# Output projection of an encoder layer: which of its eight tiles are computed by token halves

### What is the reference?

```python
D_MODEL, SEQ, N_META, DEPTH = 1024, 512, 16, 1
DN_ALPHA = (2.0 * DEPTH) ** 0.25

def swiglu(h, w_gate, w_up, w_down):
    return (jax.nn.silu(h @ w_gate) * (h @ w_up)) @ w_down

def reference(...):
    h = layer_norm(jnp.concatenate([meta, x], axis=1), ln_in_g, ln_in_b)
    h = layer_norm(DN_ALPHA * h + 0.5 * swiglu(h, ffn1...), ffn1_ln_g[0], ffn1_ln_b[0])
    # token_mixer ends in  concat([o_att, o_gla]) @ w_out   (1024 x 1024)
    h = layer_norm(DN_ALPHA * h + token_mixer(h, w_in[0], ..., w_out[0]), mix_ln_g[0], mix_ln_b[0])
    h = layer_norm(DN_ALPHA * h + 0.5 * swiglu(h, ffn2...), ffn2_ln_g[0], ffn2_ln_b[0])
    return h[:, N_META:]
```

### What does the change do?

Tiles 2 and 3 are computed over all tokens, as 0 and 1 are; only tiles 4 to 7 go by halves. On TensorE the sum of squares of the first half (`square_sums(2, 0)`) comes after the last half tile; before, it stood inside tile 5 of the second half. On ScalarE the high part of the second gate and up weight is written before the squares of the layer norm. On VectorE the calls are put in another order: the low part of the first gate and up weight (`out_weight_lo(4)`) comes before the residual of tile 4, that of the second (`out_weight_lo(5)`) after the fold of the squares and before the residual of tile 5's second half.

```diff
-FULL = {1: N_FULL, 2: 2, 3: N_FULL}
+FULL = {1: N_FULL, 2: 4, 3: N_FULL}
...
             out_part(1, False)
+            for n in range(2, FULL[2]):
+                out_part(n, True)
+                out_part(n, False)
             for n in range(FULL[2], KD - 1):
                 out_half(n, 0)
             out_half(KD - 1, 0, (6, lambda: sum_tiles(2, 0)))
-            out_half(2, 1, (4, lambda: mean(2, 0)))
-            out_half(3, 1)
-            out_half(4, 1)
-            out_half(5, 1, (3, lambda: square_sums(2, 0)))
+            out_half(4, 1, (4, lambda: mean(2, 0)))
+            out_half(5, 1)
             out_half(6, 1)
             out_half(7, 1, (6, lambda: sum_tiles(2, 1)))
+            square_sums(2, 0)
             ffn(1)
...
             split_hi(GU[1], GU[1] % 2, GU_COLS)
+            act.wait_ge(res_ready, RES[2] + 4)
+            split_hi(GU[1] + 1, (GU[1] + 1) % 2, GU_COLS)
             layer_norm_squares(2, 0)
-            act.wait_ge(res_ready, RES[2] + 4 + KD - FULL[2])
-            split_hi(GU[1] + 1, (GU[1] + 1) % 2, GU_COLS)
             layer_norm_rest(2, 0)
...
             out_weight_scale(3)
-            out_residual(2, 0)
             out_weight_lo(3)
-            out_residual(3, 0)
+            out_residual(2)
             out_max(4)
+            out_weight_scale(4)
+            out_residual(3)
+            out_weight_lo(4)
             out_residual(4, 0)
-            out_weight_scale(4)
+            out_max(5)
             out_residual(5, 0)
-            out_max(5)
+            out_weight_scale(5)
             out_residual(6, 0)
             out_residual(7, 0)
             centre(2, 0)
-            out_residual(2, 1)
-            out_residual(3, 1)
-            out_weight_scale(5)
+            out_residual(4, 1)
             fold_squares(2)
-            out_residual(4, 1)
-            out_weight_lo(4)
+            out_weight_lo(5)
             out_residual(5, 1)
+            out_residual(6, 1)
             half_rstd(2, 0)
-            out_residual(6, 1)
-            half_norm(2, 0, 0, 4)
             out_residual(7, 1)
-            half_norm(2, 0, 4, KD)
-            out_weight_lo(5)
+            half_norm(2, 0, 0, KD)
             centre(2, 1)
```

### Where does the old version spend its time?

How to read it: one execution, slowest core, us unless ns; L and a number is a source line. 1 busy time by engine, 2 the same in 40 slices (tenths; PEclk the granted TensorE clock), 3 DMA queues, 4 the chain that set the end, 5 groups by cost and what they waited for, 6 DMA issues and landing times.

```text
span 1052.5 us, 17156 instructions
## 1 busy us (share of the span) xinstructions
PE 989.1 (94%) x7001; PEld 682.7 (65%) x7001; DVE 736.3 (70%) x1259; ACT 392.1 (37%) x531; POOL 43.9 (4%) x96
## 2 busy tenths in 40 slices
PE   2999999999999999999996989989999999999995
PEld 1888888888788886875564436764444444434584
DVE  6765665678897665777568777876666667889544
ACT  5422222233433245763334652552222224342214
POOL 0000000000020000000000010000000000011000
PEclk9999999999999999999998889999999999999999
DMA  5222323223334300121111003113323232334002
GB/s 207 91 100 80 120 80 112 87 80 141 120 111 156 121 1 1 54 69 58 63 41 41 1 1 120 41 51 110 110 89 119 80 120 80 131 107 170 34 1 81
DMA packets 24967, 88.87 MB, mean 84 GB/s; under 512 B 3035, under 2 KB 5427, under 8 KB 24915
## 3 DMA queue, kind: packets, MB, share of 16 engines
q1 hardware_dynamic: 23904, 87.17, 23.7%
q10 hardware_dynamic: 1011, 0.99, 0.3%
HBM read 86.05 MB, written 2.10 MB: 84 GB/s over the span
## 4 chain that ended last, share of the span: by engine, by line
PE 69%; DVE 19%; ACT 7%; issue 3%; DMA 1%; POOL 0%; ACTq 0%; SPq 0%; DVEq 0%
PE PS L586 34%; PE PS L630 8%; PE PS L635 6%; PE PS L715 6%; PE PS L632 4%; DVE cmax L1566 4%; DVE wsp L1588 4%; ACT wsp L1158 2%; PE PS L693 1%; PE PS L996 1%; ACT H L1152 1%; DVE big L1702 1%; PE PS L838 1%; PE PS L543 1%; PE PS L978 1%
## 5 line engine op out<-in xcount | busy, mean ns | idle before, releaser
L586 PE MATMUL PS<-xs,wsp 128*128 128x264 f16 (+1 forms) x3072 | 449.3, 309 | 4.5 <-DVE wsp L1588 3.8
L586 PEld LDWEIGHTS PS<-xs,wsp 128*128 128x128 f16 x3072 | 300.6, 98 | 152.3 <-issue 4.6
L1158 ACT ACTIVATE wsp<-stage,wscale 128x2048 f16<-128x2048 f32 (+2 forms) x58 | 118.9, 2049 | 226.4 <-DVE wscale L1552 204.6
L1566 DVE TENSOR_REDUCE cmax<-stage 128x1 f32<-128x2048 f32 (+2 forms) x73 | 179.7, 2462 | 7.6 <-DMA stage<-in_w_out 3.7
L1588 DVE SCALAR_TENSOR_TENSOR wsp<-stage,wscale,wsp 128x2048 f16<-128x2048 f32 (+2 forms) x58 | 139.7, 2409 | 62.5 <-ACT wsp L1158 62.5
L630 PE MATMUL PS<-big,arena 128*128 128x264 f16 (+1 forms) x792 | 89.4, 274 | 0.0
L630 PEld LDWEIGHTS PS<-big,arena 128*128 128x128 f16 x792 | 77.5, 98 | 11.5
L1165 ACT ACTIVATE tmp_a<-PS,oscale 128x528 f32<-128x528 f32 (+1 forms) x44 | 30.5, 694 | 135.5 <-PE PS L586 132.9
L1600 DVE SCALAR_TENSOR_TENSOR big<-PS,oscale,tmp_a 128x528 f32 (+3 forms) x44 | 33.4, 758 | 66.5 <-ACT tmp_a L1165 66.3
L2305 POOL PARTITION_ALL_REDUCE call<-cmax x73 | 40.4, 553 | 919.2 <-DVE cmax L1566 919.2
L635 PE MATMUL PS<-big,wsp 128*128 128x264 f16 x660 | 74.9, 276 | 1.3 <-DVE big L1702 1.3
(11 more groups left out here) (233 smaller groups left out, 962.0 us busy)
## 6 DMA issues: line engine op xcount, KB each, us to landing
stage<-in_gate SPq DMA_DIRECT2D x44, 512.0 KB, 3.7
stage<-in_up SPq DMA_DIRECT2D x44, 512.0 KB, 4.5
stage<-in_down SPq DMA_DIRECT2D x32, 704.0 KB, 5.2
stage<-in_w_in SPq DMA_DIRECT2D x16, 512.0 KB, 4.2
stage<-in_w_out SPq DMA_DIRECT2D x8, 512.0 KB, 4.2
X<-in_x SPq DMA_DIRECT2D x4, 512.0 KB, 6.4
out_T<-H SPq DMA_DIRECT2D x16, 128.0 KB, 1.7
stage<-in_w_in SPq DMA_DIRECT2D x2, 576.0 KB, 4.8
```

What stands on the lines that cost most here:

```text
L586: return nc.tensor.matmul(dst, w, x, start=k == 0 and wp + xp == 0, stop=k == KD - 1 and xp == 1)
L1158: nc.scalar.activation(wsp[:, slot, 0, 0:cols], stage[:, slot, 0:cols], ACT.Copy, scale=wscale[:, slot:slot + 1]).then_inc(w_hi, 1)
L1566: nc.vector.tensor_reduce(cmax[:, one], stage[:, slot, 0:cols], AX.X, ALU.max, apply_absolute_value=True).then_inc(w_max, 1)
```

### How fast was the old version?

| what | before |
|---|---|
| median of 3 runs | 1053.86 us |
| the profiled execution, its own time | 1054.32 us |
| its span in the profile | 1052.5 us |
| TensorE busy with matmuls | 989.1 us (94%) |
| VectorE busy | 736.3 us (70%) |
| ScalarE busy | 392.1 us (37%) |
| first matmul of tile 2 of the projection | 639.34 us |
| first gate and up matmul of the second block | 675.19 us |
| the same for the second half of the tokens | 694.65 us |
| products from here on without a wait (hidden tile 2) | 708.29 us |

### Faster or slower?

The kernel now needs 0.61% more time.

The changed kernel takes 1062.92 us (median of 3 runs, 1060.99 to 1063.26) against 1053.86 us before. The ratio on record is 1.0061 with a 95% interval from 1.0039 to 1.0083: slower, clear of the noise, by under 1%. The two medians alone give 1.0086, so the size is less certain than the direction. The median lies 0.1 us above the upper end of the forecast range. The profiled execution took 1060.99 us.

The account below looks back on a forecast made before the run. TensorE was taken as the bound. Step by step the first product came 7.8 us later; less the 1.7 us weight wait, with small losses, about 6.7 us remained. Forecast 1060.3 us, range 1056.8 to 1062.8.

Parts of the forecast that it names:

- The matmuls themselves change by almost nothing: Tiles 2 and 3 on TensorE: two halves of 2.78 us each against an estimated 5.2 us over all tokens.
- The wait of 1.7 us for the second weight goes: TensorE's wait for the low part of the second gate and up weight is taken away, 1.7 us gained.
- forecast as 2.3, as a separate cost: Last half tile waits some 2.3 us, as fold and second low part precede the residual of tile 5's second half.
- About 4 us from the end of the sum of squares to the first product: TensorE idle through root, reciprocal, norm and high part: 3.5 us in the second half, 4 with a residual ahead.
- 1 to 1.5 us more waiting for banks in the first half: VectorE's low part and next chunk's maximum precede the residuals freeing banks of tiles 6 and 7: 1 to 1.5 us.
- The first product 7.8 us later: First gate and up product of the first half: added step by step, near 683, 7.8 us later.
- 6.7 us left at the second half's first product: After the 1.7 us wait comes off, with small losses in between, about 6.7 us of delay remain there.
- small losses: Unitemised losses between the first product and the second half's first product; the prediction gives no size of their own.
- the way to 1052.0 us: Faster case: VectorE keeps up with banks, four half tiles cover the norm; 1052.0 us; faster by over 0.2% had chance 0.05.
- All of the difference lies in this stretch: Every predicted cost and gain lay around the change, between the first half tile and the second block; none elsewhere.

### Why the prediction came out as it did

The changed kernel took 1062.92 us where 1053.86 had been measured before, slower as forecast; 1060.3 was predicted. The main cause is that the layer norm's sum of squares for the first token half was put behind the last half tile of the projection, so that no projection matmul covers the steps after it: TensorE then idles 3.71 us until the first gate and up product. With this move alone in the kernel before, the stretch from tile 2 of the projection to the third hidden tile grew by 3.36 us, against 4.9 for the whole change, and the kernel took 1058.48 us beside 1054.18. With this move alone taken back in the changed kernel, the stretch shrank by 2.5 us, from 73.85 to 71.35, and the kernel took 1057.94 us beside 1061.10. The two numbers differ because what else TensorE waits for differs: in the changed kernel a wait of 1.77 us for a residual and one of 1.63 us for the norm are left.

- *The matmuls themselves change by almost nothing.* Right: TensorE's busy time was 989.1 us and is 990.7; the 48 matmuls of tiles 2 and 3 took 10.52 us where 5.2 us for each tile was estimated.
- *The wait of 1.7 us for the second weight goes.* Right as to that wait: it is gone. But it was counted as a gain, and the pass only moved. With the sum of squares ahead of the last half tile, the stretch was 71.35 us with the early pass and 71.24 with the late one. The early pass made the last half tile wait 2.21 us for a residual; this had been forecast as 2.3, as a separate cost.
- *About 4 us from the end of the sum of squares to the first product.* Right within 0.3: the wait is 3.71 us. The Trainium skill, "Perfetto Trace Analysis", section "Optimization Strategy", advises to find the gaps on the engine that one optimizes for and then what blocks it there; this trace agrees, as the gap of 3.71 us names what ended it, the high part of the first normed tile.
- *1 to 1.5 us more waiting for banks in the first half.* Right: the three waits there are 0.92, 1.18 and 0.27 us, against 0.58 and 0.27 before, 1.5 us more. 0.3 us of it is ahead of tile 5, which the forecast did not name.
- *The first product 7.8 us later.* Too large: 6.34 us, although each of its terms is nearly right. The three costs named (1.5 at most, 2.3 and 4 us) already make 7.8, and measured they are 1.5, 2.2 and 3.7, together 7.4. What the sum left out is what goes: two small waits of the kernel before, for the sum over the tiles and for the folded squares, 0.7 us together (the two rows below: total in us, times, longest), and the shorter tiles, 0.7 us by its own figures (two times the difference of 5.56 and 5.2). By the traces TensorE waits 8.3 us up to the first product instead of 1.5, and needs 0.4 us less beside the waits: 6.34 us. How the single steps were added isn't on record.

```profile
PE PS L536 <- DVE tmp_b L1520: 0.5, 1, 0.5
PE PS L525 <- DVE stats L1509: 0.2, 1, 0.2
```

- *6.7 us left at the second half's first product.* Too large as well: 4.90 us. 1.5 of the 1.8 us are handed on from the sum above. For the rest, 0.6 us of small losses had been put behind the first product, and 0.2 came. The time that was given, 1060.3 us, lies 6.4 us above the 1053.86 of the kernel before and not 6.7, and the way to 1052.0 us names savings of 2.4 us and takes off 1.9; neither small step is explained.
- *All of the difference lies in this stretch.* The prediction put nothing elsewhere. But the medians differ by 9.1 us, and by 6.9 us where both kernels were measured again, while the stretch differs by only 4.9 and 5.3 us in the two traces of the changed kernel. In the first pair of traces 1.8 us more lie ahead of tile 2 of the projection, in code that the change does not touch. In the eight traces tile 2 starts anywhere from 637.28 to 644.72 us. The whole kernel before ranged from 1052.53 to 1060.51 us at granted clocks of 0.989 to 0.979. So it is luck that the predicted time came near the measured one, with a local sum 1.8 us too large and nothing for what lies outside; that the first product came at 683.32 us in the trace, as the forecast had it, is the same luck, since tile 2 had started 1.8 us later. Both intervals of the ratio (1.0039 to 1.0083, and 1.0047 to 1.009) hold a local loss of 4.9 to 5.3 us (1.0047 to 1.0050) alone, the second only just. Whether the changed kernel also draws a lower clock outside the stretch stays open: its seven runs had 0.979 to 0.984.

The rest of the local loss, 2.3 us, is what stays when the late sum and the early weight pass are both taken back. By TensorE's waits in that kernel it is 1.6 us more for the norm and 1.5 us more for residuals, less 1.0 us of small waits that went, together 2.1 us. The fewer half tiles are not shown to be the reason for the 1.6: there VectorE has the root's reciprocal done 1.14 us before it begins the norm, because the residual of the last half tile stands in between and waits for TensorE. The same 1.63 us stand in all three kernels that have the sum ahead of the last half tile, wherever the weight passes are. That each of these waits would be saved by undoing its own part isn't shown either: putting the residuals ahead of the weight passes in the first half made the stretch longer, 73.56 us, by a new wait of 2.55 us and half the clock behind it. The strongest way to a faster kernel that was named did not come about: VectorE did not keep up with the banks, and the norm could not be covered, since its sum came last.

### What carries over to other kernels?

When independent work covers a chain over several engines, look first at where in that work the chain's own small steps on the covering engine stand. A sum put behind the last covering tile starts the chain when nothing is left to hide it: here 0.6 us of matmul, moved by a few tiles, cost 3.4 us. The same holds for the engine that carries the chain: a residual that waits for the last covering tile, put ahead of the norm, ties the chain to the end of that tile. Moving a long pass on an engine that runs in program order doesn't remove it; ask which result behind its new place is waited for, and compare that with the wait that goes.

### What did the runs show of the hardware?

TensorE's granted clock fell to its lower level (0.50, 1.2 GHz instead of 2.4) around the new waits. In the changed kernel, microsecond by microsecond (the window, then busy time and instructions of TensorE, of its weight loads, of VectorE, ScalarE and GpSimd, then the granted clock, the DMA share and GB/s):

```profile
681.00:682.00 1.00, 0.00 (x0) 0.00 (x0) 1.00 (x2) 0.00 (x0) 0.00 (x0) 1.00 0.00 0
...
684.00:685.00 1.00, 0.76 (x6) 0.51 (x6) 0.84 (x3) 1.00 (x3) 0.00 (x0) 0.89 0.00 0
685.00:686.00 1.00, 0.99 (x5) 0.60 (x5) 0.84 (x3) 1.00 (x3) 0.00 (x0) 0.50 0.00 0
...
688.00:689.00 1.00, 1.00 (x10) 0.86 (x9) 0.84 (x3) 1.00 (x4) 0.00 (x0) 0.90 0.00 0
```

It idled for 3.7 us, and from 685 to 688 us it had half the clock. The same came in all four traces with a wait of 3.5 to 3.7 us there (in one of them, the changed kernel measured again, already in the last 1.2 us of the wait), and behind the wait of 2.55 us in the kernel with the residuals ahead of the weight passes. It never came in this stretch of the kernel before, whose longest wait there is 1.65 us. It isn't a matter of one wait's length alone: with the sum of squares one tile sooner there was a wait of 1.63 us and no fall, but with the weight pass moved back as well, or the residuals put ahead of the weight passes, the clock fell after the same 1.63 us. What it cost varied. In the changed kernel nothing: from the first product to the second half's sum of squares (L543) 10.87 us passed, as with the sum of squares one tile sooner, where the clock stood at 1.00 and the matmuls waited for each normed tile instead. Where it was measured again it was 0.4 us. With the weight pass alone moved back the clock fell twice, and the second time, behind a wait of 1.65 us, cost 1.7 us for 24 matmuls (4.46 us instead of 2.79). The Trainium skill, "TensorE: Matmul & The Clock Gate", section "HAM oscillation — how this bites in real kernels", describes a kernel in which waits for a DMA between groups of matmuls bring the slower clock back each time, and the matmuls after them pay for it. Here the waits are for VectorE and ScalarE, and the traces agree as to the clock, since the half level stood for about 3 us or more each time, and matmuls of 0.27 us took up to 0.42; as to the price they agree only where the matmuls had nothing else to wait for.
